# Token rows of q, k and v from the un-normalised input, with bkv and bq first in each layer

**Profiler page.** The page is one execution under the profiler, slowest core; times in us unless marked ns, Lnnn a source line. Parts: engine busy times, 40 slices in busy tenths (PEclk is TensorE's granted clock), DMA queues, the critical chain, the costliest instruction groups (busy, mean ns, idle before and its releaser), DMA issues.

```text
span 1662.9 us, 26574 instructions
## 1 busy us (share of the span) xinstructions
PE 1650.2 (99%) x9548; PEld 1442.0 (87%) x9548; DVE 1401.7 (84%) x1655; ACT 1206.7 (73%) x1513; POOL 80.5 (5%) x105
## 2 busy tenths in 40 slices
PE   8999999999999999999999999999999999999998
PEld 8989998889999999988888888888888888888886
DVE  7898876455689896799999899999999999899997
ACT  5687665444557875588888888888888887888885
POOL 0231000000003100040000000000000000000010
PEclk9999999999999999999999999999999999999999
DMA  8659555555555545499999999999999999999995
GB/s 295 208 182 382 162 177 178 191 189 178 177 159 152 157 145 165 144 368 405 377 386 387 368 397 374 357 408 385 351 411 371 369 407 370 370 400 360 389 405 219
DMA packets 163439, 493.66 MB, mean 297 GB/s; under 512 B 8624, under 2 KB 13024, under 8 KB 163360
## 3 DMA queue, kind: packets, MB, share of 16 engines
q1 hardware_dynamic: 156672, 471.28, 76.9%
q0 software_dynamic: 6576, 21.23, 4.0%
q10 hardware_dynamic: 112, 0.08, 0.0%
HBM read 475.23 MB, written 17.32 MB: 296 GB/s over the span
## 4 chain that ended last, share of the span: by engine, by line
PE 96%; DVE 2%; ACT 1%; DMA 1%; issue 0%; SPq 0%; ACTq 0%
PE bank L1493 30%; PE bank L1495 29%; PE bank L1494 29%; PE bank L1824 1%; PE bank L1649 1%; PE bank L1680 1%; DVE wlo L974 1%; PE bank L1665 1%; PE bank L1618 1%; DMA raw<-in_w_in 1%; PE bank L1635 0%; PE bank L1812 0%; PE bank L1602 0%; PE bank L1697 0%; DVE big L1024 0%
## 5 line engine op out<-in xcount | busy, mean ns | idle before, releaser
L974 DVE TENSOR_TENSOR wlo<-raw,whi 128x1024 fp32r<-128x1024 f32 x878 | 1046.6, 1222 | 193.9 <-ACT whi L643 113.0
L811 ACT ACTIVATE whi<-raw 128x1024 fp32r<-128x1024 f32 x672 | 706.7, 1062 | 152.7 <-PE bank L1495 149.4
L1493 PE MATMUL bank<-whi,act 128*128 128x512 f32 (+1 forms) x1536 | 598.6, 390 | 0.5 <-DVE wlo L974 0.3
L1495 PE MATMUL bank<-whi,act 128*128 128x512 f32 (+1 forms) x1536 | 594.9, 387 | 0.0
L1494 PE MATMUL bank<-wlo,act 128*128 128x512 f32 (+1 forms) x1536 | 594.4, 387 | 0.0
L1495 PEld LDWEIGHTS bank<-whi,act 128*128 128x128 f32 x1536 | 288.5, 188 | 59.3
L1493 PEld LDWEIGHTS bank<-whi,act 128*128 128x128 f32 x1536 | 288.6, 188 | 58.9 <-DVE wlo L974 1.8
L1494 PEld LDWEIGHTS bank<-wlo,act 128*128 128x128 f32 x1536 | 288.7, 188 | 57.2
L643 ACT ACTIVATE whi<-raw 128x1024 fp32r<-128x1024 f32 x206 | 214.8, 1057 | 105.7 <-PE bank L1495 103.7
L1493 PE MATMUL bank<-hhi,whi 128*128 128x256 f32 x896 | 257.9, 288 | 0.0
L1494 PE MATMUL bank<-hlo,whi 128*128 128x256 f32 x896 | 253.3, 283 | 0.0
(11 more groups left out here) (214 smaller groups left out, 1075.5 us busy)
## 6 DMA issues: line engine op xcount, KB each, us to landing
raw<-in_moe_w SPq DMA_DIRECT2D x336, 1024.0 KB, 8.1
raw<-in_w_in SPq DMA_DIRECT2D x49, 1024.0 KB, 5.2
raw<-in_ffn_w SPq DMA_DIRECT2D x33, 1024.0 KB, 5.1
slot_rows<-zero POOLq DMA_DIRECT2D x9, 1024.0 KB, 18.5
raw<-in_w_o SPq DMA_DIRECT2D x8, 1024.0 KB, 5.1
raw<-in_wb_w_out SPq DMA_DIRECT2D x4, 1024.0 KB, 5.0
raw<-in_na_w_out SPq DMA_DIRECT2D x4, 1024.0 KB, 6.2
raw<-in_conv_w_out SPq DMA_DIRECT2D x4, 1024.0 KB, 5.0
```

The costliest lines, as they stand in the source:

```text
L811: sc.activation(whi[:, s * PIECE:(s + 1) * PIECE], raw[:, r:r + PIECE], ACT.Copy).then_inc(hi_ready, 1)
L974: dv.tensor_tensor(wlo[:, w], raw[:, r:r + PIECE], whi[:, w].bitcast(F32), ALU.subtract).then_inc(lo_ready, 1)
L1493: pe.matmul(out, ahi, bhi, start=first, stop=False, skip_group_check=True)
L1495: return pe.matmul(out, alo, bhi, start=False, stop=last, skip_group_check=True)
```

**Old kernel.**

- median of 3 runs: 1667.8 us (1666.79 to 1667.83)
- the profiled execution: 1664.92 us, its span 1662.9 us
- PE busy: 1650.2 us, 99%
- DVE busy: 1401.7 us, 84%
- ACT busy: 1206.7 us, 73%
- granted clock of TensorE, mean: 0.999

**Reference program.**

```python
h = rmsnorm(x, attn_norm_g[layer])
z = h @ w_in[layer]
za, zbq, zbk, zbv, zc, zg = jnp.split(z, SPLITS, axis=-1)
y_a = conv_mixer(za, ...)      # a*sigmoid(g), depthwise conv of width 31, LayerNorm, silu, @ conv_w_out
ob = window_attention(zbq (8 heads), zbk, zbv (2 heads), ...)       # q and k are rmsnormed per head of 64
y_b = ob @ wb_w_out[layer]
cq, ck, cv = jnp.split(zc, 3, axis=-1)
oc = neighbourhood_attention(cq, ck, cv (8 heads each), ...)        # q and k are rmsnormed per head of 64
y_c = oc @ na_w_out[layer]
g = jax.nn.sigmoid(zg + gate_b[layer]).reshape(bsz, s_len, 3, D_MODEL)
merged = g[:, :, 0] * y_a + g[:, :, 1] * y_b + g[:, :, 2] * y_c
x = x + merged @ w_o[layer]
```

**Modification.** The blocks bkv and bq come first in each layer, then g and a, then cv, cq, ck. All of q, k and v are made with the tokens still and the weights moving (token rows, 512 columns at a time, 256 in bkv), from the lifted input instead of the normalised one; ScalarE multiplies by the root mean square of each token while it evacuates. The sums of squares per head become a reduction on VectorE, the norm of k a product on VectorE with a broadcast operand, and TensorE transposes the q and k rows (`turn_rows`), which ScalarE copies out with the gain. The normalised input, now needed only from gB0 on, is made in four parts later in the layer. The taps begin with cv, end with C0, and go in another order.

```diff
-    w = [("g", "w_in", 0, 8, 512, 512), ("a", "w_in", 0, 8, 0, 512), ("bkv", "w_in", 0, 8, 1536, 256),
-         ("bq", "w_in", 0, 8, 1024, 512), ("cq", "w_in", 0, 8, 1792, 512), ("ck", "w_in", 0, 8, 2304, 512),
-         ("cv", "w_in", 0, 8, 2816, 512)]
+    w = [("bkv", "w_in", 0, 8, 1536, 256), ("bq", "w_in", 0, 8, 1024, 512), ("g", "w_in", 0, 8, 512, 512),
+         ("a", "w_in", 0, 8, 0, 512), ("cv", "w_in", 0, 8, 2816, 512), ("cq", "w_in", 0, 8, 1792, 512),
+         ("ck", "w_in", 0, 8, 2304, 512)]
...
+    first = do("lift0", "rms1") + (do("lift1", "rms1") if l else []) + do("half0", "bkv")
+    first += (([] if l else do("lift1", "rms1")) + do("half1", "bkv") + sums + q("bq", 0, 1) + do("sumsq0", "rms1")
+              + do("roots", "rms1") + do("evac", "bkv") + (do("tables", "t5") if l == 0 else []) + q("bq", 2)
+              + do("reduce", "bks") + do("roots", "bks") + do("spread", "rms1") + do("rb", "rms1") + q("bq", 3)
+              + do("evac", "bq") + q("g", 0) + do("knorm", "bks") + q("g", 1) + do("qturn", "bkv") + do("qturn", "bq") + q("g", 2)
+              + do("reduce", "bqs") + do("roots", "bqs") + q("g", 3) + do("scaled", "g") + q("a", 0) + do("evac", "g") + q("a", 1)
+              + attend(0) + q("a", 2, 3) + do("evac", "a"))
...
+    return (first + q("cv", 0, 1) + reach(0) + q("cv", 2) + norm(0) + q("cv", 3) + do("evac", "cv")
+            + q("cq", 0) + put(0) + q("cq", 1) + reach(1) + q("cq", 2) + norm(1) + q("cq", 3) + do("evac", "cq")
+            + q("ck", 0) + put(1) + q("ck", 1) + reach(2) + q("ck", 2) + do("qturn", "cq") + do("reduce", "cqs")
+            + do("roots", "cqs") + norm(2) + q("ck", 3) + norm(3) + do("evac", "ck")
...
-CONV_TAPS = {"bq": (4, 4, 4, 4), "cq": (3, 3, 3, 3), "ck": (2, 2, 2, 2), "cv": (2, 2, 2, 2), "gB0": (2, 2, 2, 2),
-             "gB1": (2, 2, 2, 2), "B0": (1, 2), "B1": (1, 2), "gC0": (3, 3, 3, 3), "gC1": (3, 3, 3, 3), "gA0": (2, 2, 3, 3)}
+CONV_TAPS = {"cv": (3, 3, 3, 3), "cq": (3, 3, 3, 3), "ck": (2, 2, 2, 2), "gB0": (2, 2, 2, 2), "gB1": (3, 3, 3, 3),
+             "B0": (2, 2), "B1": (2, 2), "gC0": (3, 3, 3, 3), "gC1": (3, 3, 3, 3), "gA0": (3, 3, 3, 3), "C0": (4, 3)}
...
                     for i, b in enumerate((b0, b1)):
-                        sc.activation(qk[:, base + i * 512:base + (i + 1) * 512], b[:], ACT.Copy)
-                        ins = sc.activation(sq[:, i * 512:(i + 1) * 512], b[:], ACT.Square)
+                        sc.activation(qk[:, base + i * 512:base + (i + 1) * 512], b[:], ACT.Copy, scale=token_rms(i))
+                    for i, b in enumerate((b0, b1)):
+                        ins = sc.activation(sq[:, i * 512:(i + 1) * 512], b[:], ACT.Square, scale=token_rms(i))
...
+            def row_sum(key):
+                l, name = key
+                o, w = ROWS[name]
+                act_evac.wait(dv, (l, ROWS_OF[name]))
+                reduced.fire(dv.tensor_reduce(stat[:, o:o + w], sq[:, 0:w * HD].rearrange("p (n f) -> p n f", f=HD), AX.X, ALU.add), key)
...
-                    if name == "g":
-                        lift_lo.wait(pe, (l, "rms1", k + 1))
+                    if name == "bkv":
+                        lift_lo.wait(pe, (l, "rms1", k + PIECE // ncol - 1))
...
-                        if name in ("cv", "bkv") or name[:2] in ("f1", "f3"):
+                        if name in ("bkv", "bq", "cq", "ck", "cv") or name[:2] in ("f1", "f3"):
                             for t in range(2):
                                 hi, lo = shi[:, t * P:(t + 1) * P], slo[:, t * P:(t + 1) * P]
-                                if name != "bkv":
-                                    ins = mm3(b[t][:, 0:ncol], hi, lo, vhi[:, kk], vlo[:, kk], first, last)
-                                else:
-                                    ins = mm3(b[1][:, t * P:(t + 1) * P], hi, lo, vhi[:, kk, P:2 * P], vlo[:, kk, P:2 * P],
-                                              first and t == 0, last)
-                        if name != "cv" and name[:2] not in ("f1", "f3"):
-                            for mt in range(tiles if name != "bkv" else 1):
+                                ins = mm3(b[t][:, 0:ncol], hi, lo, vhi[:, kk], vlo[:, kk], first, last)
+                        else:
+                            for mt in range(tiles):
...
-            def sum_heads(key):
-
-                n = 1 if key[1] == "bks" else 4
-                for t in range(2):
-                    for i in range(n):
-                        o = 2 * (t * n + i)
-                        ins = pe.matmul(auxbank(key)[:, o:o + 2], sq[:, i * S + t * P:i * S + (t + 1) * P], blk64[:, ::HD],
-                                        start=True, stop=True, skip_group_check=True)
-                aux_done.fire(ins, key)
+            def turn_rows(key):
...
+                b = turn_banks(key)
+                for i in range(n):
+                    for t in range(2):
+                        o = base + t * n * P + i * P
+                        ins = pe.transpose(b[i // 2][:, (i % 2) * S + t * P:(i % 2) * S + (t + 1) * P], qk[:, o:o + P], ident)
+                q_turned.fire(ins, key)
```

More of the change, by code:

```diff
@@ L170, in steps @@
     sums = do("square0", "rms1") + do("square1", "rms1") + do("fold", "rms1")
-    if l == 0:
-        first = do("lift0", "rms1") + do("quart0", "g") + do("lift1", "rms1") + do("quart1", "g")
-    else:
[L174 to L178, removed]
+    q = lambda n, *i: [(f"quart{x}", (l, n)) for x in i]
+    first = do("lift0", "rms1") + (do("lift1", "rms1") if l else []) + do("half0", "bkv")
[5 more added lines that the diff above has]
+              + attend(0) + q("a", 2, 3) + do("evac", "a"))
     if l == 0:
@@ L184, in steps @@
                 + do("ahead", "w1") + do("evac", "wo1"))
[L185 to L192, removed]
+    norm = lambda i: do(f"norm{i}", "rms1")
+    reach = lambda g: do("scale", g) + do("turn", g) + (attend(g + 1) if g < 7 else [])
+    put = lambda g: do("apply", g)
+    return (first + q("cv", 0, 1) + reach(0) + q("cv", 2) + norm(0) + q("cv", 3) + do("evac", "cv")
+            + q("cq", 0) + put(0) + q("cq", 1) + reach(1) + q("cq", 2) + norm(1) + q("cq", 3) + do("evac", "cq")
+            + q("ck", 0) + put(1) + q("ck", 1) + reach(2) + q("ck", 2) + do("qturn", "cq") + do("reduce", "cqs")
+            + do("roots", "cqs") + norm(2) + q("ck", 3) + norm(3) + do("evac", "ck")
+            + q("gB0", 0) + put(2) + do("reduce", "cks") + do("roots", "cks") + q("gB0", 1) + do("scale", 3) + do("turn", 3)
+            + do("knorm", "cks") + q("gB0", 2) + do("qturn", "ck") + q("gB0", 3) + do("evac", "gB0")
+            + q("gB1", 0) + put(3) + q("gB1", 1) + attend(4) + q("gB1", 2, 3) + do("evac", "gB1")
+            + blk("B0") + reach(4) + do("half0", "B1") + put(4) + do("half1", "B1") + do("evac", "B1")
+            + q("gC0", 0, 1) + reach(5) + q("gC0", 2, 3) + do("evac", "gC0")
+            + q("gC1", 0) + put(5) + q("gC1", 1) + reach(6) + q("gC1", 2, 3) + do("evac", "gC1")
+            + q("gA0", 0) + put(6) + q("gA0", 1) + reach(7) + q("gA0", 2, 3) + put(7) + do("evac", "gA0") + blk("C0")
             + do("lnmean", "lnmean") + blk("C1") + do("sums", "ln") + do("roots", "ln")
@@ L339, in lift_gain, with rows_of, turn_banks @@
             return pcol("attn_g" if key[1] == "rms1" else "ffn_g", key[0] * KT + k)
+        ROWS_OF = {"bks": "bkv", "bqs": "bq", "cqs": "cq", "cks": "ck"}
         Q = {"bq": 0, "bk": 4, "swap": 5, "cq": 6, "ck": 10}
-        cact = {"A": 0, "B": 2048, "C": 4096}
+        def rows_of(name):
+            n = 1 if name in ("bkv", "bks") else 4
+            return Q[{"bkv": "bk", "bks": "bk", "cks": "ck"}.get(name, name)] * S, n
+        def turn_banks(key):
+            return {"bkv": bank[7:8], "bq": bank[6:8]}.get(key[1], bank[2 * PAIR[key]:2 * PAIR[key] + 2])
+        cact = {"A": 0, "B": 4096, "C": 2048}
         raw_loaded = [sem(f"raw_loaded{i}") for i in range(NRAW)]
@@ L368, in build_trunk @@
         h_hi, h_lo = signal("h_hi", split_keys), signal("h_lo", split_keys)
-        normed = signal("normed", [(l, u) for l in L for u in ("bks'0", "swap", "cks'0", "cks'1")])
+        row_sums = [(l, n) for l in L for n in ("bks", "bqs", "cqs", "cks")]
+        reduced, sqrt_done = signal("reduced", row_sums), signal("sqrt_done", row_sums)
+        knormed = signal("knormed", [(l, n) for l in L for n in ("bks", "cks")])
+        turned_rows = [(l, n) for l in L for n in ("bkv", "bq", "cq", "ck")]
+        q_turned, q_ready, swapped = signal("q_turned", turned_rows), signal("q_ready", turned_rows), signal("swapped", L)
         root = signal("root", [key for l in L for kind, key in STEPS[l] + (FFN_STEPS if l == 0 else [])
                                if kind == "roots"])
-        conv_step = signal("conv_step", [(l, j, m) for l in L for j in range(TAPS) for m in range(4)])
+        conv_step = signal("conv_step", [(l, j, m) for l in L for j, m in TAP_ORDER])
         ln_sq = signal("ln_sq", L)
@@ L660, in roots @@
```

(97 more changed lines are left out.)

74 lines of the change are left out of this document (47 added, 27 removed).

**Estimate beforehand.** The prediction took TensorE as the limit: 18.3 us less work there gives 1649.5 us, and about 5 us of waits on VectorE plus under 1 us for lifted tiles give 1655 us, range 1645 to 1665 us.

**Outcome.** Run time went up by 2.2%.

| | before | changed |
|---|---|---|
| median, same chip | 1667.82 us (4 runs) | 1704.05 us (4 runs, 1702.83 to 1705.55) |
| ratio, 95% interval | | 1.0219 (1.0201 to 1.0237) |
| span of the profiled execution | 1662.9 us | 1703.7 us |
| granted clock of TensorE, mean | 0.999 | 0.987 |

What follows compares the result with a forecast made beforehand.

Steps and rivals of the forecast that it cites:

- The saving on TensorE: TensorE over both layers: wider steps 3.7 us, bkv 5.0 us, fewer small instructions 9.6 us, 18.3 us saved in sum.
- six blocks in 512-column steps: bq, cq and ck turn from 96 matmuls of 256 columns into 48 of 512, saving 3.7 us over six blocks.
- a cheaper bkv: bkv drops its 128-column half: one k goes from 1.03 to 0.72 us, 5.0 us saved in two layers.
- 26 transposes in place of 72 small instructions per layer: On TensorE, 52 head-sum and 20 spread instructions go (7.6 us), 26 transposes come (2.8 us); 9.6 us saved over both layers.
- each instruction taken from TensorE shortens the span: TensorE shows no idle time between 40 and 180 us, so each instruction removed shortens the span if VectorE keeps up.
- VectorE gives part of this back: Taps begin two blocks later, their room shrinking some 17 us; TensorE waits for splits or scores, 5 us in all.
- The 2 to 3 us per layer: Estimated TensorE wait in each layer for a split or a score from VectorE, 5 us in all.
- The way to the other side: Attention groups: late taps fill VectorE, chains outlast covering blocks, 11 us of new waits per layer, 1671 us; slower given 0.10.

**Why the prediction was wrong.**

**The saving on TensorE: the mechanism held and the size nearly.** The prediction counted 18.3 us less work for TensorE: six blocks in 512-column steps, a cheaper bkv, and 26 transposes in place of 72 small instructions per layer. The steps measured are the ones assumed (0.12 and 0.23 us, 0.11 us for a transpose). What was really saved follows from the two traces: TensorE's waits grew from 3.3 to 46.9 us, without the 2.9 us that both have at the start, so by about 44 us; the work it did at half clock took about 12 us more than at full clock (summed over 1 us slices, busy time times what is missing from the granted clock; zero in the kernel before); and the span grew by 40.8 us. So TensorE's work shrank by 44 + 12 - 41 = 15 us. The 3 us that are missing were not traced to an instruction. What did not hold is the premise that each instruction taken from TensorE shortens the span.

**The step that failed: "VectorE gives part of this back", 5 us in all.** The waits were 44 us, almost nine times as much, and 12 us of longer work at the low clock, which was not thought of, came on top. The 2 to 3 us per layer were an estimate with no chain of instructions behind it: the prediction weighed VectorE's busy time against the stretch, 126 of 140 us, and the work that comes and goes in it. In the changed kernel VectorE is busy for 115 of the same 140 us and TensorE still stands for 20 of them. Share of busy time was the wrong measure. And ScalarE, 104 of 140 us busy before, did not come into the sum at all.

**The main cause.** In the attention groups beside q, k and v the time is set by a loop through three in-order queues: scores on TensorE, bias and maxima on VectorE, exponentials on ScalarE, division on ScalarE, transposes on TensorE, and between them, in the same queues, the splits of the weights, the taps, the evacuations, the sums and norms. In the kernel before, TensorE's own work for a round, from one group's transposes to the next group's, was longer than that loop: 16.52 us (72.60 to 89.12 us) and 17.98 us in the next. Two rounds of the kernel before (PE, PEld, DVE, ACT, POOL busy, clock, DMA, GB/s) show TensorE without a gap and VectorE nearly so, and the division for the transposes at 89.12 us is done at 86.41 us, 2.7 us ahead of them:

```profile
72.60:89.12 16.52, 16.52 (x138) 15.46 (x137) 15.11 (x31) 12.63 (x27) 4.33 (x6) 1.00 0.53 152
89.12:107.10 17.98, 17.98 (x108) 14.94 (x107) 17.25 (x34) 14.80 (x29) 4.41 (x6) 1.00 0.59 162
...
84.71 1.70 ACT L785 ACTIVATE big<-big,stat 128x256 f32<-128x256 f32 x4
```

From its start at 72.60 us the loop took 13.8 us there. In the changed kernel it takes 17.8 us in the first round, while TensorE's work has shrunk to 14.5 us, and 20.3 and 29.2 us in the next two:

```profile
61.30:79.06 17.76, 14.51 (x72) 10.87 (x72) 15.85 (x32) 10.69 (x23) 4.59 (x6) 1.00 0.52 142
79.06:99.38 20.32, 16.13 (x73) 11.86 (x73) 17.12 (x34) 11.95 (x25) 4.48 (x6) 0.92 0.44 123
99.38:128.57 29.19, 17.54 (x105) 14.07 (x105) 21.87 (x40) 15.46 (x31) 12.58 (x17) 0.80 0.84 283
```

The division now stands behind the evacuation of a block. In the third round, which ends with the longest wait, two parts of the normalisation, an evacuation and two reductions of the row form stand in the chain ahead of it. That TensorE's work is no longer what counts was shown by adding to it: with about 20 us of useless matmuls in these blocks the kernel took 1704.7 us, ratio 1.0234 (1.0217 to 1.0251), where it had been 1.0219 (1.0201 to 1.0237); about 12 us of them were left after what the higher clock gave back. That the loop counts and not the one step where TensorE stands was shown by moving that step: with the division of the probabilities placed earlier, TensorE's 39.5 us wait for it fell to 0.7 us, and the kernel was as slow as before, ratio 1.0222 (1.0205 to 1.0239), for 30 us of the wait came back at two other instructions.

**What makes the loop long, in parts.** With the normalisation taken out from between the groups the changed kernel is 25.2 us slower than the kernel before instead of 36.2. With nearly all work of the taps left out it is 23.2 us slower, while the same cut changes the kernel before by -0.4 us. With both it is still 18.1 us slower; each of these figures is from one run. I had expected the two together to make TensorE the limit again, at 1650 to 1672 us, and that failed. In that kernel a plain round takes 15.5 us with 14.6 us of work for TensorE, and costs a wait of 0.95 us; the next one, in which the row form's copies, evacuation, reduction and root for q and k of the neighbourhood attention stand too, takes 21.2 us and costs 4.50 us; and 4.6 us more are waits for splits behind the place where the normalisation was put. The row form put into the old order of blocks and groups, with the normalisation where it was, is 19.0 us slower than the kernel before, and 11.7 us slower (one run) with most of the taps' work left out; in both TensorE waits mostly for the norm of k on VectorE, ahead of the transposes of k, 22.9 and 10.8 us. This path, evacuation, reduction, root, reciprocal, product, transposes, copy, is new, and crosses five times between engines; before, VectorE took the norm straight from a bank that TensorE had filled.

**What stays open.** The 18 us that remain without the normalisation and the taps are not divided by a run: the plain rounds, the longer path of the norms and the moved normalisation all lie in them. The cost of the new reductions is not settled either: with them cut to a sixteenth the ratio was 1.0203 (1.0186 to 1.0220), 3.1 us less by the medians, with an interval that overlaps that of the changed kernel. No run has the new order without the row form, so the order's share, 17 us, is a difference and not a measurement, and in the old order I tried only one placement of the new steps.

**The way to the other side that the prediction named** came near this mechanism, VectorE at full load and each group's chain longer than the blocks that cover it, for 11 us of waits per layer and 1671 us. The chain longer than the blocks was right; the waits were twice that, and VectorE was not at full load (115 of 140 us). The round of a group could have been read from the trace of the kernel before: the time between two groups' transposes, and ScalarE's queue between them.

In the Trainium skill, "Perfetto Trace Analysis", section "Optimizing Scalar/DVE Operations", it says that where the Scalar and Vector engines "aren't saturated, but are causing bubbles on other engines", breaking up instructions may let work be completed sooner. The trace agrees with the first half: VectorE is busy for 61 and ScalarE for 45 of the 80 us from 60 to 140 us, and TensorE has 19 us of bubbles there. No run here broke up an instruction.

**What to carry to other kernels.**

Where an engine is full only because the others are hidden under it, work taken from it is worth little past the point at which the loop of its partners shows: read the period of one round (here the distance between the transposes of two groups) and add up the in-order queues of the other engines over this round, waits included, before counting the saving. A share of busy time well under 100% is no slack when the work stands in a chain. And to learn whether the waiting engine still matters, pad it: if 20 us more change nothing, as here, look at the loop; a wait that vanishes at one instruction and returns at the next says the same.

**What the hardware showed that was not expected.**

Waits of TensorE cost more than their length. At 117.6 us it falls idle for 10.97 us, and the granted clock goes to its lower level, 1.2 GHz (0.50 of full speed from 122 to 134 us); behind the wait the timeline of PE in the changed kernel reads:

```profile
128.57 1.97 PE L1738 MATMUL bank<-con,big 128*128 128x128 f32 x8 [10.97 <-ACT big L847]
...
130.97 0.41 PE L1561 MATMUL bank<-hhi,whi 128*128 128x256 f32 x1
131.19 0.41 PE L1562 MATMUL bank<-hlo,whi 128*128 128x256 f32 x1
...
134.56 0.28 PE L1561 MATMUL bank<-hhi,whi 128*128 128x256 f32 x1
134.68 0.28 PE L1562 MATMUL bank<-hlo,whi 128*128 128x256 f32 x1
```

A step of 256 columns takes 0.21 us until 134.2 us, then 0.12 us again. After a wait of 3.26 us at 75.8 us the eight scores took 2.08 us, where they take 1.07 us at full clock. The Trainium skill, "TensorE: Matmul & The Clock Gate", section "What's actually happening", lists 1.2 GHz as the clock of the idle engine; the trace agrees. Over the changed kernel this came to about 12 us of longer work, and about 3.4 us in the padded one. Yet the padded kernel was not faster. So it seems that what the clock cost TensorE was for the most part spent while the other engines were the limit anyway; no run changed the clock alone.
